# Attention and delta rule on one core: sink maximum and negation in one operation, first convolution taps on ScalarE

## What was changed

For each group of heads, the maximum with the sink and the negation become one operation, the minimum of the negated maximum and the negated sink; the sinks are negated once ahead of the loop, and the sink's own exponent is made by an addition that waits for that result. The first taps (a product with one factor per partition) of the q and k convolutions of head 0 go to ScalarE, behind its copy of group 14. VectorE makes the second tap of the q convolution ahead of its take of the fourth projection.

```diff
+        SINK_NEG = stat[:, 0:QH]
...
+            def first_tap(n):
+
+                act.wait_ge(evacuated, V_DN + n + 1)
+                a(CONV[n], HEAD0[n], ACT.Copy, s["s_exp"], scale=par[:, P_CONV + 4 * n + 3:P_CONV + 4 * n + 4])
...
             exps(0)
             exps(1)
             for i in range(CH * KVH):
+                if i == CH * KVH - 1:
+                    act.wait_ge(s["s_psum"], CH)
+                    first_tap(0)
+                    act.wait_ge(s["s_masked"], CH * KVH)
+                    first_tap(1)
                 probs_t(i)
...
-                tt(mx, mx, sink, ALU.max, s["s_max2"])
-                dve.wait_ge(s["s_max2"], i + 1)
-                nc.vector.tensor_scalar(stat[:, st:st + 4], mx, -1.0, None, ALU.mult).then_inc(s["s_bias"], 1)
-                tt(stat[:, st + 8:st + 12], sink, mx, ALU.subtract, s["s_bias"])
+                nc.vector.scalar_tensor_tensor(stat[:, st:st + 4], mx, -1.0, SINK_NEG[:, kv * GRP:(kv + 1) * GRP],
+                                               ALU.mult, ALU.min).then_inc(s["s_bias"], 1)
+                dve.wait_ge(s["s_bias"], 2 * i + 1)
+                tt(stat[:, st + 8:st + 12], sink, stat[:, st:st + 4], ALU.add, s["s_bias"])
...
+            nc.vector.tensor_scalar(SINK_NEG, par[:, P_SINK:P_SINK + QH], -1.0, None, ALU.mult).then_inc(s["s_max2"], 1)
             dve.wait_ge(s["masks_in"], 16)
+            dve.wait_ge(s["s_max2"], 1)
...
                 for j in taps:
                     if j == 0:
                         continue
-                    dve.wait_ge(s["conv"], bump(h, 12, 12 * ahead + 4 * n + j))
+                    by_act = h == 0 and ahead == 0 and n < 2 and j == 1
+                    if by_act:
+                        dve.wait_ge(s["s_exp"], (GRP + 1) * CH * KVH + n + 1)
+                    else:
+                        dve.wait_ge(s["conv"], bump(h, 12, 12 * ahead + 4 * n + j))
                     nc.vector.scalar_tensor_tensor(dst[:, j:], src[:, :SEQ - j], tap(3 - j), dst[:, j:],
-                                                   ALU.mult, ALU.add).then_inc(s["conv"], 1)
+                                                   ALU.mult, ALU.add).then_inc(s["conv"], 2 if by_act else 1)
...
+            conv(0, 0, HEAD0, taps=(1,))
             take(V_DN + 3, 0, HEAD0[3])
...
-            conv(0, 0, HEAD0)
+            conv(0, 0, HEAD0, taps=(2, 3))
...
                 if h == 0:
-                    conv(0, 1, raw)
+                    conv(0, 1, raw, taps=(1, 2, 3))
```

More of the change, by code:

```diff
@@ L1863, in _, with conv, tap @@
             take(V_DN, 0, HEAD0[0])
+            def conv(h, n, raw=A, ahead=0, taps=range(4)):
+                src, dst = raw[n], CONV[n]
+                def tap(j):
+                    return par[:, bass.ds(P_CONV + h * 12 + ahead * 12 + n * 4 + j, 1)]
+                if 0 in taps:
+                    dve.wait_ge(evacuated, V_DN + h * 4 + ahead * 4 + n + 1)
+                    nc.vector.tensor_scalar(dst, src, tap(3), None, ALU.mult).then_inc(s["conv"], 1)
+                for j in taps:
+                    if j == 0:
+                        continue
+                    by_act = h == 0 and ahead == 0 and n < 2 and j == 1
[3 more added lines that the diff above has]
+                        dve.wait_ge(s["conv"], bump(h, 12, 12 * ahead + 4 * n + j))
+                    nc.vector.scalar_tensor_tensor(dst[:, j:], src[:, :SEQ - j], tap(3 - j), dst[:, j:],
+                                                   ALU.mult, ALU.add).then_inc(s["conv"], 2 if by_act else 1)
             last_fill = {att_fill(n, part): KVH * n + min(part, 1) for n in range(CH) for part in range(ATT_PARTS)}
@@ L1884, in partial_out @@
                 tt(mix[:, m, :], mix[:, m, :], pairs[:, (v_out + m) % 2, :], ALU.add, evacuated)
[L1887 to L1899, removed]
-                    dve.wait_ge(s["conv"], bump(h, 12, 12 * ahead + 4 * n + j))
-                    nc.vector.scalar_tensor_tensor(dst[:, j:], src[:, :SEQ - j], tap(3 - j), dst[:, j:],
-                                                   ALU.mult, ALU.add).then_inc(s["conv"], 1)
-            conv(0, 0, HEAD0)
+            conv(0, 0, HEAD0, taps=(2, 3))
             def dn_gains(h, k):
```

## The computation

```python
s = jnp.einsum('bnqhgd,bnkhd->bnhgqk', qb, kw) * scale      # 8 blocks of 128 queries, 256 keys
s = jnp.where(valid, s, -jnp.inf)
probs = jax.nn.softmax(jnp.concatenate([s, sink], axis=-1), axis=-1)[..., :-1]
o = jnp.einsum('bnhgqk,bnkhd->bnqhgd', probs, vw)

qkv = jax.nn.silu(causal_conv(jnp.concatenate([q, k, v], axis=-1), conv_w))   # DN_CONV = 4
qc, kc, vc = jnp.split(qkv, 3, axis=-1)
qc = l2norm(qc.reshape(shp)) * (DN_HEAD_DIM ** -0.5)
kc = l2norm(kc.reshape(shp))
o = chunk_gated_delta_rule(qc, kc, vc, g, beta)
```

## Baseline

| | us |
|---|---|
| time before, median of 3 | 2493.02 (2489.05 to 2496.16) |
| profiled execution, its own time | 2492.07 |
| its span in the profile | 2490.3 |
| PE busy | 2387.1 (96%) |
| DVE (VectorE) busy | 1842.2 (74%) |
| ACT (ScalarE) busy | 943.6 (38%) |
| POOL (GpSimd) busy | 1267.7 (51%) |

### Profiler output for the unedited kernel

How to read it: one execution, slowest core, us unless ns; L and a number is a source line. 1 busy time by engine, 2 the same in 40 slices (tenths; PEclk the granted TensorE clock), 3 DMA queues, 4 the chain that set the end, 5 groups by cost and what they waited for, 6 DMA issues and landing times.

```text
span 2490.3 us, 38938 instructions
## 1 busy us (share of the span) xinstructions
PE 2387.1 (96%) x15284; PEld 1893.9 (76%) x15284; DVE 1842.2 (74%) x2356; ACT 943.6 (38%) x1488; POOL 1267.7 (51%) x1143
## 2 busy tenths in 40 slices
PE   8888999999999999999999999999999999999997
PEld 6766777777778877878777778787777877778885
DVE  3676565647877898888946777778487777888887
ACT  3154223315333344344424344444153333444433
POOL 4622333545555545544467656556655555455442
PEclk9998999999999999999999999999999999999998
DMA  4200101210444474434122111111314444744432
GB/s 156 77 18 18 36 22 33 85 52 32 142 142 163 156 255 169 169 111 143 52 68 85 54 35 35 35 44 49 107 40 148 161 149 147 239 163 152 136 126 95
DMA packets 109709, 254.99 MB, mean 102 GB/s; under 512 B 9312, under 2 KB 9568, under 8 KB 107360
## 3 DMA queue, kind: packets, MB, share of 16 engines
q1 hardware_dynamic: 104112, 233.82, 27.7%
q10 hardware_dynamic: 5424, 18.75, 2.2%
HBM read 182.28 MB, written 67.63 MB: 100 GB/s over the span
## 4 chain that ended last, share of the span: by engine, by line
PE 32%; DVE 12%; issue 3%; ACT 1%; POOL 1%; DMA 1%; SPq 0%; DVEq 0%; ACTq 0%; POOLq 0%
PE pairs L687 22%; PE mid L687 10%; DVE work L1757 2%; DVE tmp L1757 2%; DVE res L1757 2%; DVE work_r L1757 2%; DMA w_raw<-w_up 1%; DVE w_raw L1757 1%; DVE tmp L2176 1%; DVE work L2143 1%; POOL w_hi L650 0%; DVE x_lo L1761 0%; POOL w_lo L654 0%; DVE res L2632 0%; DVE x_lo_raw L1757 0%
## 5 line engine op out<-in xcount | busy, mean ns | idle before, releaser
L687 PE MATMUL pairs<-x_hi,w_hi 128*128 128x512 f32 x1592 | 544.5, 406 | 31.8 <-DVE x_lo L1761 14.0
L687 PE MATMUL pairs<-x_lo,w_hi 128*128 128x512 f32 x1592 | 528.6, 396 | 0.5 <-issue 0.5
L687 PE MATMUL pairs<-x_hi,w_lo 128*128 128x512 f32 x1592 | 525.4, 394 | 1.1 <-issue 1.1
L687 PEld LDWEIGHTS pairs<-x_hi,w_hi 128*128 128x128 f32 x1592 | 285.4, 190 | 117.0 <-issue 37.7
L670 POOL TENSOR_TENSOR w_lo<-w_raw,w_hi 128x512 fp32r<-128x512 f32 x150 | 237.9, 1595 | 221.2 <-ACT w_hi L1284 221.1
L687 PEld LDWEIGHTS pairs<-x_hi,w_lo 128*128 128x128 f32 x1592 | 297.9, 189 | 64.5 <-issue 1.2
L687 PEld LDWEIGHTS pairs<-x_lo,w_hi 128*128 128x128 f32 x1592 | 297.0, 189 | 62.5 <-issue 1.3
L687 PE MATMUL pairs<-work_r,w_hi 128*128 128x512 f32 x1072 | 330.1, 392 | 5.1 <-DVE work_r L1757 2.1
L687 PE MATMUL mid<-work_r,w_hi 128*128 128x512 f32 x992 | 311.2, 395 | 17.0 <-DVE work_r L1757 12.1
L654 POOL TENSOR_TENSOR w_lo<-w_raw,w_hi 128x256 fp32r<-128x256 f32 x312 | 314.6, 1039 | 6.5
L647 POOL TENSOR_TENSOR idle<-idle 128x1 f32<-128x1 f32 x78 | 20.1, 258 | 563.6 <-PE pairs L687 554.7
(11 more groups left out here) (217 smaller groups left out, 3876.0 us busy)
## 6 DMA issues: line engine op xcount, KB each, us to landing
h_ops<-work SPq DMA_DIRECT2D x224, 256.0 KB, 4.4
w_raw<-w_stream SPq DMA_DIRECT2D x81, 512.0 KB, 3.5
w_raw<-w_up SPq DMA_DIRECT2D x120, 256.0 KB, 3.9
out_sq<-h_ops SPq DMA_DIRECT2D x28, 1024.0 KB, 5.1
x_lo_raw<-h_ops SPq DMA_DIRECT2D x28, 1024.0 KB, 5.1
work<-w_down SPq DMA_DIRECT2D x16, 1024.0 KB, 6.7
out_sq<-w_down SPq DMA_DIRECT2D x8, 1024.0 KB, 7.3
x_lo_raw<-w_down SPq DMA_DIRECT2D x8, 1024.0 KB, 5.4
```

The lines of the kernel that those rows point to most:

```text
L687: return nc.tensor.matmul(out, w, x, start=start, stop=stop)
```

## Forecast, written ahead of the run

Where the change acts, neither TensorE nor VectorE is full; they alternate. Gains of 3.0 (convolutions) + 0.6 (maximum) + 0.6 (clock) = 4.2 us, 0.17% of the time, gave a forecast of 2489 us, between 2481 and 2496.

## Measured

About level: a run takes 0.26% less time than it did.

| | before | after |
|---|---|---|
| time, median of 20 runs each, us | 2492.77 (2484.60 to 2502.28) | 2487.07 (2479.75 to 2494.96) |
| ratio after / before | | 0.9974, 95% interval 0.9965 to 0.9983 |
| span of the profiled execution, us | 2490.3 | 2483.6 |

The change makes the kernel faster by 0.26% by the ratio; its interval is 4.2 to 8.7 us of 2492.77 us, and the medians differ by 5.7 us. Head of the page after: span, then busy time, share and instructions of each engine.

A forecast was written before the change was run, and what follows sets the result against it.

The forecast's parts named there:

- Path and sign: End of attention: VectorE's convolution taps, then ScalarE's SiLU and square, hold TensorE still for 5.14 us; shortening this makes the kernel faster.
- the likeliest case: Whole kernel: time within 0.3% of before, chance 0.78; faster by over 0.3% had 0.15, slower 0.07.
- The convolution term: End of attention: both first taps and one accumulated tap leave VectorE's chain, 0.74 + 0.88 + 1.38 = 3.0 us gained.
- ScalarE's taps in its wait: End of attention: ScalarE's two taps, about 1 us each, fit its 1.94 us wait; 0.1 or 0.2 us delay costs nothing.
- The merged maximum: Attention: removes at most the 0.17 us negation from the path in each of 8 blocks, 0.6 us in all.
- The clock: Behind TensorE's long wait: a shorter wait may keep part of the fall to 0.50 at full speed, 0.6 us gained.
- The way to slower: Delta-rule heads: shifted waits lower the clock in full-speed stretches, ScalarE's taps delay the last block; about 2501 us, slower 0.07.

## Review

### Why the prediction was right, and which terms were mis-sized

**The main cause.** The kernel is faster because VectorE has less to do between its last take of attention and the end of the k convolution, a stretch on which TensorE stood still. With the convolution part alone the kernel took 4.7 us (1.2 to 8.2) less, and the stretch from the last transposes to TensorE's first sum of squares fell from 15.94 to 12.35 us; with the merged maximum alone that stretch stayed at 15.94 us and the time at 0.9994 (0.9981 to 1.0007) of before. Both together took 0.9974 (0.9965 to 0.9983) of before, 2487.07 against 2492.77 us.

**Path and sign: right.** The prediction took the path through VectorE's taps and ScalarE's SiLU and square to TensorE's wait of 5.14 us. After the change that wait is 1.56 us. It forecast 2489 us and within 0.3% as the likeliest case; the median is 2487.07 us, a gain of 0.26%, near the edge of that case.

**The convolution term: mis-sized, 3.0 us forecast, 3.59 us measured.** The prediction added the durations of what leaves the chain, 0.74 + 0.88 us of first taps and 1.38 us, a third of three taps. It took the remaining taps at the length that they had. But two of them had been slowed. Without GpSimd at work a tap takes 1.27 to 1.28 us, in the kernel before one took 1.50 and one 1.63 us:

```profile
210.26 1.50 DVE L1901 SCALAR_TENSOR_TENSOR res<-work,par,res 128x1022 f32<-128x1022 f32 x1
...
215.24 1.30 DVE L1901 SCALAR_TENSOR_TENSOR work<-work,par 128x1022 f32<-128x1022 f32 x1
216.58 1.63 DVE L1901 SCALAR_TENSOR_TENSOR work<-work,par 128x1021 f32<-128x1021 f32 x1
```

```profile
210.28 5.64 POOL L650 TENSOR_SCALAR w_hi<-w_raw 128x256 fp32r<-128x256 f32 x4
216.00 5.59 POOL L654 TENSOR_TENSOR w_lo<-w_raw,w_hi 128x256 fp32r<-128x256 f32 x4
```

The first table is VectorE's, the second GpSimd's. GpSimd splits the next weights from 210.28 us and makes their low parts from 216.00 us, and both long taps ran beside it: one starts 0.02 us ahead of the split, the other 0.58 us behind the start of the low parts. The kernel with the merged maximum alone repeats both, with 1.49 and 1.62 us at the same places. But not every tap beside GpSimd is long: the one that started at 215.24 us ran across the start of the low parts in 1.30 us, and after the change VectorE's first tap of k ran from 208.89 us across the start of the split at 208.99 us in 1.28 us. Of the 36 taps of the q and k convolutions that VectorE accumulates in the six profiles, 13 ran without GpSimd's split or low parts and took 1.27 to 1.28 us; of the 23 beside them, 17 took 1.28 to 1.30 us and 6 took 1.41 to 1.63 us. Which of them is lengthened no start explains here. GpSimd pays as well: its four low parts took 5.59 us there. After the change the taps are over at 212.8 us, before the low parts begin, none takes more than 1.30 us, and those four parts take 2.78 us:

```profile
215.56 2.78 POOL L655 TENSOR_TENSOR w_lo<-w_raw,w_hi 128x256 fp32r<-128x256 f32 x4
```

So the stretch gains (1.50 - 1.30) + (1.63 - 1.30) = 0.53 us that the sum did not have; the removed operations themselves, 0.74 + 0.88 + 1.28 = 2.90 us, and the gaps around them make the rest. With the tap ahead of the take put back behind it, two taps were again long beside GpSimd's split (1.45 and 1.41 us), and the stretch was 1.62 us longer for a tap of 1.28 us. The Trainium skill says in "SBUF — State Buffer", section "Who interferes with whom", that a VectorE instruction with two SBUF inputs contends with a GpSimd instruction that reads SBUF, and that issue order decides who is blocked. A tap reads both the projection and its own sum from SBUF; the trace agrees in that taps longer than 1.30 us are found only beside GpSimd, and in that GpSimd's pieces grow beside the taps (low parts of 1.12 and 1.70 us in the kernel before, 0.73 us each after it). That this port is the cause was not tested by taking GpSimd's work away.

**ScalarE's taps in its wait: right.** Forecast was about 1 us each in a wait of 1.94 us, at no cost. They took 1.14 and 1.15 us and overlap by 0.10 us; ScalarE's copy behind them starts 0.03 us later relative to the last transposes, and TensorE's product with the values does not start later.

**The merged maximum: right.** Forecast was 0.6 us over 8 blocks. An attention block from the middle of the loop fell from 10.88 us to 10.80 or 10.81 us in the three kernels with the merge, and stayed at 10.87 to 10.88 us in those without; 8 times 0.08 us is 0.6 us. The new wait of the operation behind the merged one keeps the rest of what the removed operation took.

**The clock: right in size, wrong in place.** Forecast was 0.6 us from a shorter stay at the low clock behind TensorE's wait. The prediction put the fall down to the long wait, but the clock also fell after the wait of 1.56 us: there the sums of squares ran at full speed (0.64 us instead of 1.08 us for each eight), and the fall to 0.50 came at 217 us, in TensorE's next wait of 2.12 us. No time came back there, as the next product starts 3.19 us behind the first sum of squares in both kernels. It waits for ScalarE's logarithm, and that for a table load which ends only after the sums do. Before, then after:

```profile
223.62 3.75 PE L687 MATMUL mid<-cst,work 128*128 128x128 f32 x16 [1.26 <-ACT work L1284]
```

```profile
215.98 1.28 ACT L1416 ACT_TABLE_LOAD   x1
...
218.26 3.75 PE L688 MATMUL mid<-cst,work 128*128 128x128 f32 x16 [2.12 <-ACT work L1285]
```

What came back is a second stretch at 0.50, from 231 to 234 us of before, worth 0.49 us: the kernel after has none in that work, and the next eight-chunk product of the delta rule starts 14.04 us behind the first sum of squares, 14.53 us before. It is there in both profiles with a wait of 5.14 us (before and the merge alone), and in none of the four with 1.55 to 3.17 us. That a shorter wait keeps the second one away is what these six single profiles suggest; it was not shown by anything else.

**What the two spans show beyond that is not tied to the change.** The profiled executions differ by 6.7 us. 0.59 us of it exists before the scores of the second block. In attention, before has a stretch of low clock at 126 to 130 us (0.67 there) that the profile after does not have, and it makes the step from the second to the third block's scores 14.74 us instead of 13.03 us. The merge does not remove it: the kernel with the merge but no tap ahead of the take has it too (14.60 us), and that with the old maximum and the new taps has not (13.16 us). The step from the sixth to the seventh block's scores went the other way, from 15.57 to 16.47 us, with more time at 0.50; over the six kernels it took 15.14 to 16.65 us with no tie to the merge or to the taps.

**The way to slower** that the prediction named, low clock moving into full-speed stretches, did not come about: no profile shows a new low stretch from the convolutions to 236 us, that of the full change shows none up to 437 us, where the first cast behind these stages starts, and the time is below that of before. Behind them it has one that before lacks (0.50 from 470 to 475 us, 1.00 before); it is there with the merge alone and with the convolution part alone too, and no run tells what brings it. The profile with the merge alone has one more, from 335 to 345 us (0.77 to 0.89).

The sum of what the change did where it acts is 3.59 + 0.49 + 0.6 = 4.7 us, where 4.2 us were forecast. It lies inside the measured 4.2 to 8.7 us; the median difference of 5.7 us is 1 us above it, which the scatter of single runs (15 to 18 us between the fastest and the slowest of one kernel) leaves open.

### What to carry to other kernels

Look for an engine's wait just ahead of a chain that another engine has to sit out, and move the head of the chain into it: with VectorE alone making two taps in its own wait of 2.58 us, 2.79 of the 3.59 us were there without any help from ScalarE. Price what leaves a chain by its durations, and then ask of what stays whether it ran beside GpSimd: a tap that gets out of the way of a weight split can become shorter itself (1.63 us before, 1.30 us after). Where TensorE's next product waits for a ScalarE table load that ends later than TensorE's own work, running that work faster gives nothing: it started 3.19 us behind the first sum of squares at either clock.

### What the runs showed of the hardware

- VectorE's accumulated tap over 128x1024 float32, both tensors in SBUF: 1.27 to 1.28 us alone; beside GpSimd's weight split or low parts 1.28 to 1.30 us in 17 cases and 1.41 to 1.63 us in 6. GpSimd's 128x256 subtraction: 0.73 us a piece alone (four in 2.78 us), 1.12 to 1.71 us a piece beside VectorE in the kernel before (four in 5.59 us).
- The copy that spreads the gates over 128x1024 took 1.21 us beside GpSimd's low parts at the first head of before, and 0.88 us beside its split after the change, also where VectorE alone made the taps. At the later heads it took 0.68 us, at 270.88 us of before also while GpSimd made low parts.
- ScalarE's product of a 128x1024 tile with one factor per partition took 1.14 us, VectorE's 0.74 us; ScalarE's was free because its wait was.
- A second fall of the granted clock to 0.50, which began 3 us after the clock had come back from the first (231 and 228 us of before), is in both profiles with TensorE's wait of 5.14 us and in none of the four with 1.55 to 3.17 us.
